# A separate input for the GLU columns, an interleaved forget gate, and earlier ring slots in a two-layer decoder step

**Profiler page.** One profiled execution on the slowest core, in us unless ns is written; L12 is line 12 of the kernel. 1 busy time (PEld: TensorE's weight loads), 2 busy tenths in 40 slices (PEclk: granted clock), 3 DMA queues, 4 the chain that ended last, 5 costly groups with the idle time before them and its releaser, 6 DMA issues.

```text
span 365.1 us, 6352 instructions; the slowest of 8 cores (360.1 to 365.1 us)
## 1 busy us (share of the span) xinstructions
PE 352.2 (96%) x2642; PEld 244.0 (67%) x2642; DVE 216.0 (59%) x368; ACT 179.3 (49%) x251; POOL 32.9 (9%) x46
## 2 busy tenths in 40 slices
PE   8999999799979999999999999999999999999995
PEld 8889785578766557888888888887764443444332
DVE  1597969999696646998877869878321101110001
ACT  2573733173465848999879767678220222100000
POOL 5000591050410000000000000000000000000000
PEclk9999999999999999999999999999999999999999
DMA  7989998831995149999999999999999999999981
GB/s 208 274 289 334 336 236 243 255 98 48 313 303 161 59 169 280 337 340 348 349 332 354 343 342 343 333 325 355 343 341 347 339 337 349 333 337 339 308 307 51
DMA packets 17213, 104.42 MB, mean 286 GB/s; under 512 B 2336, under 2 KB 3688, under 8 KB 5664
## 3 DMA queue, kind: packets, MB, share of 16 engines
q1 hardware_dynamic: 14688, 98.49, 80.9%
q0 software_dynamic: 1520, 4.40, 4.4%
q10 hardware_dynamic: 976, 1.11, 1.1%
HBM read 102.57 MB, written 1.14 MB: 284 GB/s over the span
## 4 chain that ended last, share of the span: by engine, by line
PE 67%; DMA 18%; DVE 8%; ACT 2%; issue 2%; SPq 1%; DVEq 0%; ACTq 0%
DMA w_raw<-in_w 18%; PE ps L809 14%; PE ps L539 11%; PE ps L541 11%; PE ps L540 11%; PE ps L815 7%; DVE w_lo L1322 2%; PE ps L798 2%; DVE conv L1408 2%; PE ps L532 1%; PE ps L658 1%; PE ps L909 1%; DVE soft L1500 1%; PE ps L851 1%; PE ps L691 1%
## 5 line engine op out<-in xcount | busy, mean ns | idle before, releaser
L1322 DVE TENSOR_TENSOR w_lo<-w_raw,w_hi 128x2048 fp32r<-128x2048 f32 x44 | 98.8, 2285 | 11.0 <-ACT w_hi L1026 11.0
L1026 ACT ACTIVATE w_hi<-w_raw 128x2048 fp32r<-128x2048 f32 x44 | 82.8, 1913 | 19.7 <-DMA w_raw<-in_w 13.8
L539 PE MATMUL ps<-w_hi,x_hi 128*128 128x512 f32 x96 | 38.9, 405 | 1.3 <-DVE w_lo L1322 1.0
L541 PE MATMUL ps<-w_hi,x_lo 128*128 128x512 f32 x96 | 38.0, 396 | 0.0
L540 PE MATMUL ps<-w_lo,x_hi 128*128 128x512 f32 x96 | 38.0, 395 | 0.0
L1408 DVE SCALAR_TENSOR_TENSOR conv<-glu,vec,conv 128x128 f32<-128x128 f32 x120 | 36.7, 373 | 0.0
L809 PE MATMUL ps<-w_raw,a_f 128*32 128x512 f32 x256 | 30.5, 594 | 0.5 <-DMA w_raw<-in_w 0.5
L1668 DVE COPY a_f<-ps 128x384 f32<-128x384 f32 x8 | 4.1, 553 | 44.7 <-PE ps L853 44.7
L809 PE MATMUL ps<-w_raw,x_f 128*32 128x512 f32 x256 | 30.5, 594 | 0.0
L539 PE MATMUL ps<-w_hi,h_hi 128*128 128x512 f32 x64 | 25.8, 403 | 0.5 <-DVE w_lo L1318 0.5
L539 PE MATMUL ps<-w_hi,a_hi 128*128 128x512 f32 x64 | 25.6, 400 | 0.0
(11 more groups left out here) (256 smaller groups left out, 543.4 us busy)
## 6 DMA issues: line engine op xcount, KB each, us to landing
w_raw<-in_w SPq DMA_DIRECT2D x89, 1024.0 KB, 12.4
xT<-in_x SPq DMA_DIRECT2D x4, 512.0 KB, 8.6
cst<-in_cst SPq DMA_DIRECT2D x1, 1376.5 KB, 28.5
w_raw<-in_w SPq DMA_DIRECT2D x2, 512.0 KB, 6.3
ws<-in_ws POOLq DMA_DIRECT2D x1, 512.0 KB, 8.6
sgu_g<-in_sgu_g POOLq DMA_DIRECT2D x1, 512.0 KB, 10.1
sgu_b<-in_sgu_b POOLq DMA_DIRECT2D x1, 512.0 KB, 12.2
x<-in_xt ACTq DMA_DIRECT2D x1, 512.0 KB, 3.6
```

What stands on the lines that cost most here:

```text
L539: pe.matmul(out, hi, to_hi, start=first, stop=False)
L541: return pe.matmul(out, lo, to_hi, start=False, stop=last)
L1026: act.activation(w_hi[hi_slot[m]][:, :, :], w_raw[slot[n // 2]][:, :, :], ACT.Copy).then_inc(hi_done, 2)
L1322: dve.tensor_tensor(w_lo[slot[n // 2]][:, :, :], w_raw[slot[n // 2]][:, :, :], w_hi[hi_slot[m]][:, :, :].bitcast(F32), ALU.subtract).then_ ...
```

**Timings so far.**

| | before |
|---|---|
| median of 3 runs | 369.18 us |
| profiled execution, its own time | 367.19 us |
| its span (slowest core) | 365.1 us |
| TensorE matmul busy | 352.2 us (96%) |
| VectorE, ScalarE busy | 216.0 us (59%), 179.3 us (49%) |
| DMA bytes | 104.42 MB, mean 286 GB/s |

**Reference program.**

```python
a_in, q, k, v, logf = ab_project(hp, wi, bf, qg, kg)          # h @ w_in, split; q, k RMS-normed per head
a_out, hist_p = conformer_conv(a_in, zero_hist, cw, cb, lg, lb)  # GLU -> 31 taps -> LayerNorm -> silu
att = fox_prompt(q, k, v, jnp.cumsum(logf, axis=1))           # softmax(q k / 8 + f_q - f_k) v
xp = xp + jnp.concatenate([a_out, att.reshape(*att.shape[:2], D_B)], axis=-1) @ wo
...
mix_p, _ = chunk_spatial_gate(hp, w_in_c[o], sgu_ln_g[o], sgu_ln_b[o], w_spatial[o], b_spatial[o], w_out_c[o])
xp = xp + mix_p
...
xp = xp + sq_relu_mlp(rms_norm(xp, norm_ffn_g[layer]), w_ff_up[layer], w_ff_down[layer])
```

**Patch.** The last 158 columns of x come as an input of their own (`xg`), read ahead of the first weights; x itself follows in four parts between the first weight pairs. The forget gate runs in four parts behind GLU tiles 1, 3, 5 and 6, and the sums of squares move behind tile 6. There are 14 warming loops in place of 29, and no filling ones. The taps ahead of the key tiles are taken out and the batches between the key norms changed; the count of all taps stays. Two late ring slots join two pairs earlier. Three of eight softmax scalings move from VectorE to ScalarE, and ten loads of residuals move from ScalarE's queue to SyncE's, between weight pairs.

```diff
-JOINS = {17: AFTER_V, 18: AFTER_SCORES, 21: AFTER_SAMPLES, 22: AFTER_VALUES}
+JOINS = {17: AFTER_V, 18: AFTER_SCORES, 19: AFTER_SAMPLES, 20: AFTER_VALUES}
...
-WARM, FILL = 29, 7
+ON_ACT = (1, 3, 5)
+WARM = 14
+FORGET = (1, 3, 5, 6)
...
             sp.dma_start(vec[:, :], i["vec"]).then_inc(vec_in, 16)
-            x_tiles(0)
+            sp.dma_start(xg[:, :, :], i["xg"]).then_inc(xg_in, 16)
             first_block(0, w_first)
-            x_tiles(1)
-            x_tiles(2)
-            x_tiles(3)
             sp.dma_start(wfg[:, :, :], i["wfg"]).then_inc(wfg_in, 16)
             first_block(1, w_in[0])
+            x_tiles(0)
             weights(1)
+            x_tiles(1)
+            weights(2)
+            x_tiles(2)
+            weights(3)
+            x_tiles(3)
             sp.dma_start(pt[:, :], i["pages"].broadcast_to([P, REQ * PAGES])).then_inc(pt_in, 16)
             sp.dma_start(hist[:, :, :, :], i["hist"]).then_inc(hist_in, 16)
-            for p in range(2, BLOCKS // 2):
+            for p in range(4, BLOCKS // 2):
                 weights(p)
+                if 2 * p == B_SO - 4:
+                    sp.wait_ge(x_new, 2 * DG)
+                    sp.wait_ge(pad_done, 2)
...
-                    if b == B_GLU and k == 1:
-                        keep_warm(FILL)
...
-            def forget_gate():
+            def forget_gate(g):
                 pe.wait_ge(wf_ok, 1)
-                for k in range(KT):
+                pe.wait_ge(x_in[g], 16)
+                for k in range(2 * g, 2 * g + 2):
...
-                if j == 0:
-                    forget_gate()
-                if j == 2:
+                if j in FORGET:
+                    forget_gate(FORGET.index(j))
+                if j == 2 * CT - 2:
                     pe.wait_ge(sq_summed, KT)
...
+            def scale_head(n):
+                act.wait_ge(recip_done, ON_ACT.index(n) + 1)
+                act.activation(prob(n), prob(n), ACT.Copy, scale=soft[:, 2, n:n + 1]).then_inc(act_p_ok, 1)
...
             dve.wait_ge(r_done, 1)
-            glu_out(0)
-            glu_out(1)
+            lo_upto(B_K + 2)
             for t in range(QT):
                 rows, c = slice(SW * t, SW * t + H), slice(P * t, P * t + P)
                 it = dve.tensor_tensor(gate[:, 1, c], ps[rows, 5, 0:P], r_b[rows, c], ALU.mult)
             it.then_inc(fg_scaled, 1)
-            glu_half(0)
-            taps(2)
-            lo_upto(B_K + 2)
+            glu_out(0)
+            glu_out(1)
             glu_out(2)
-            taps(4)
             glu_out(3)
             lo_upto(B_Q)
+            glu_half(0)
             glu_half(1)
-            taps(4)
...
-            for t, (first, then, block) in enumerate(((4, 4, B_Q), (4, 4, B_V + 2), (4, 4, B_V + 4), (4, 14, B_V + 4))):
+            for t, (first, then, block) in enumerate(((2, 4, B_Q), (4, 2, B_V + 2), (2, 2, B_V + 4), (0, 10, B_V + 4))):
                 sum_heads(t)
                 taps(first)
                 norm_heads(t)
                 lo_upto(block)
                 taps(then)
```

More of the change, by code:

```diff
@@ L278, in build @@
         x_in = [sem(f"x_in{g}") for g in range(4)]
-        xt_in, vec_in, cst_in, wfg_in, hist_in = sem("xt_in"), sem("vec_in"), sem("cst_in"), sem("wfg_in"), sem("hist_in")
+        xt_in, xg_in, vec_in, cst_in, wfg_in, hist_in = sem("xt_in"), sem("xg_in"), sem("vec_in"), sem("cst_in"), sem("wfg_in"), sem("hist_in")
         pt_in, lf_in, kc_in, vc_in, sgu_in = sem("pt_in"), sem("lf_in"), sem("kc_in"), sem("vc_in"), sem("sgu_in")
@@ L296, in build @@
         v_ok = sem("v_ok")
-        s_done, max_done, exp_done, p_ok = sem("s_done"), sem("max_done"), sem("exp_done"), sem("p_ok")
+        s_done, max_done, exp_done, recip_done = sem("s_done"), sem("max_done"), sem("exp_done"), sem("recip_done")
+        p_ok, act_p_ok = sem("p_ok"), sem("act_p_ok")
         p_turned, p_copied, pv_done, pv_ok = sem("p_turned"), sem("p_copied"), sem("pv_done"), sem("pv_ok")
@@ L421, in _, with residual @@
             sp.dma_start(vec[:, :], i["vec"]).then_inc(vec_in, 16)
-            x_tiles(0)
+            sp.dma_start(xg[:, :, :], i["xg"]).then_inc(xg_in, 16)
             first_block(0, w_first)
-            x_tiles(1)
-            x_tiles(2)
-            x_tiles(3)
             sp.dma_start(wfg[:, :, :], i["wfg"]).then_inc(wfg_in, 16)
             first_block(1, w_in[0])
+            x_tiles(0)
             weights(1)
+            x_tiles(1)
[3 more added lines that the diff above has]
+            x_tiles(3)
             sp.dma_start(pt[:, :], i["pages"].broadcast_to([P, REQ * PAGES])).then_inc(pt_in, 16)
             sp.dma_start(hist[:, :, :, :], i["hist"]).then_inc(hist_in, 16)
-            for p in range(2, BLOCKS // 2):
+            def residual(dst, src, at, width):
+                sp.dma_start(dst, src.rearrange("p (g c) -> p g c", g=DG)[:, :, at:at + width]).then_inc(packed_in, 16)
+            for p in range(4, BLOCKS // 2):
                 weights(p)
+                if 2 * p == B_SO - 4:
+                    sp.wait_ge(x_new, 2 * DG)
+                    sp.wait_ge(pad_done, 2)
+                    for t in range(2):
+                        residual(x_p[OWN * t:OWN * t + OWN, :, 0:QG], x1[OWN:P, :], QG * t, QG)
+                    sp.dma_start(fold[:, :, :], i["fold"]).then_inc(fold_in, 16)
+                elif B_SO - 2 <= 2 * p <= B_SO + 4:
+                    j = p - (B_SO - 2) // 2
+                    for r in range(REQ):
+                        at = SW * j + NQ * r
+                        residual(x_p[at:at + NQ, :, QG:XW], x1[GAP * r:GAP * r + NQ, :], P * j, P)
                 if 2 * p == B_K + 2:
@@ L667, in turn_p @@
             def turn_p(n):
-                pe.wait_ge(p_ok, n + 1)
+                if n in ON_ACT:
+                    pe.wait_ge(act_p_ok, ON_ACT.index(n) + 1)
+                else:
+                    pe.wait_ge(p_ok, n + 1 - sum(m < n for m in ON_ACT))
                 if n == 0:
@@ L1029, in _ @@
             act.preload_act_table_set("natural_log_exp_and_others")
[L1030 to L1034, removed]
-            act.wait_ge(vec_in, 16)
-            for k in range(KT):
-                act.activation(h_hi[:, k, :], xT[:, k, :], ACT.Copy, scale=vec[:, V_MIX[0] + k:V_MIX[0] + k + 1])\
-                   .then_inc(hh_done, 1)
+            act.wait_ge(vec_in, 16)
+            for g in range(4):
+                act.wait_ge(x_in[g], 16)
+                for k in range(2 * g, 2 * g + 2):
+                    if k >= SQ:
+                        act.wait_ge(sq_summed, k - SQ + 1)
+                    act.activation(sq[:, k % SQ, :], xT[:, k, :], ACT.Square).then_inc(sq_done, 1)
+                for k in range(2 * g, 2 * g + 2):
+                    act.activation(h_hi[:, k, :], xT[:, k, :], ACT.Copy, scale=vec[:, V_MIX[0] + k:V_MIX[0] + k + 1])\
+                       .then_inc(hh_done, 1)
             def rsqrt(dst, src, scale, bias, done):
@@ L1047, in _ @@
             rsqrt(r_b[:, :], ps[:, 7, :], 1.0 / D, eps[:, 0:1], r_done)
+            hi_upto(B_K + 2)
             act.wait_ge(row_e, 1)
             rsqrt(row_r[:, :], row_eps[:, 0:QT], 1.0 / RMS_EPS, 0.0, row_ok)
+            hi_upto(B_Q)
             for c in range(CT):
[L1051 to L1054, removed]
                 act.wait_ge(glu_read, c + 1)
@@ L1138, in _ @@
                                accum_out=soft[:, 1, n:n + 1]).then_inc(exp_done, 1)
+                if n - 1 in ON_ACT:
+                    scale_head(n - 1)
             def copy_p(n):
@@ L1234, in _ @@
             norm_x(1, B_DOWN0, 4 * GB)
[L1235 to L1242, removed]
             act.wait_ge(x_r, 2)
@@ L1266, in _ @@
             hi_upto(B_SO)
[L1267 to L1270, removed]
             gated_out(0)
@@ L1326, in _ @@
             dve.wait_ge(vec_in, 16)
[L1327 to L1331, removed]
+            dve.wait_ge(xg_in, 16)
+            for k in range(KT):
+                dve.tensor_scalar(xg[:, k, :], xg[:, k, :], column(V_MIX[0] + k), None, ALU.mult).then_inc(xg_done, 1)
+            dve.wait_ge(wfg_in, 16)
+            dve.tensor_tensor(wfg[:, :, :], wfg[:, :, :],
+                              vec[:, V_MIX[0]:V_MIX[0] + KT].rearrange("p (k a) -> p k a", a=1).broadcast_to([P, KT, SW]), ALU.mult)\
+               .then_inc(wf_ok, 1)
             def summed(k):
@@ L1340, in summed @@
                     dve.tensor_tensor(sq_sum[:, :], sq_sum[:, :], sq[:, k % SQ, :], ALU.add).then_inc(sq_summed, 1)
[L1342 to L1352, removed]
             def split_h(k):
-                dve.wait_ge(xg_done, k + 1)
                 dve.wait_ge(hh_done, k + 1)
@@ L1358, in split_h @@
                                          in1=h_hi[:, k, :].bitcast(F32), op0=ALU.mult, op1=ALU.subtract).then_inc(hl_done, 1)
-            dve.wait_ge(fg_done, 1)
-            for k in range(KT):
-                split_h(k)
+            for g in range(4):
+                for k in range(2 * g, 2 * g + 2):
```

(13 more changed lines are left out.)

**Effect.** The kernel now needs 2.4% more time.

The changed kernel takes 375.85 us (374.95 to 376.75, 4 runs), the kernel before 368.75 us in the same comparison; the ratio is 1.0237 with a 95% interval of 1.0199 to 1.0275. Ratios here compare executions in the usual, fast state alone, so they are not the quotients of the medians beside them, which take in a few slow ones. The changed kernel is slower, by about 7 us, and 0.35 us above the top of the range; whether by more than 2% the interval just leaves open. The profiled execution took 374.95 us, its span on the slowest core is 373.1 us.

What follows compares the result with a forecast made beforehand. It took TensorE's in-order program as the limit, early shifts reaching the end almost one for one. Keys +2.0, transpose wait -2.0, taps +4.7, scalings -1.0, tighter scores -1.0 made +2.7 us: 371.5 us forecast, range 365.5 to 375.5.

Steps and rivals of the forecast that it cites:

- 26 taps, 7.0 us, less 2.34 us to spare: 4.7 us reach TensorE: Convolution behind the softmax: 26 moved taps cost VectorE 7.0 us, 2.34 us fit its spare time, 4.7 us delay TensorE.
- What the wait costs: TensorE's channel sums, waiting for the last tap: priced at 4.7 us, with no term for slower matmuls behind it.
- The keys come 2 us later because the weights land later: Key tiles: the new input, about 0.65 MB, stands ahead of weight pair 4; keys at about 36 us, 2 us lost.
- The scores start when they did: Start of the scores: keys 2 us later and a removed key transpose wait of 1.99 us cancel, so no shift.
- The wait of the last key transpose goes, 1.99 us back: Last key transpose: fewer taps between the key norms remove its 1.99 us wait, counted as 2 us back.
- Three softmax scalings on ScalarE give 1 us of VectorE's time back, and tighter scores up to 1 us more: Softmax: three scalings of 0.49 us leave VectorE, returning about 1 us; tighter scores return up to 1 us more.
- The ring slots taken earlier shorten nothing while TensorE is the limit: Weight loads for the tail: two extra slots bring weights forward and cover the tail, but gain no time.

**Why the prediction was wrong.**

The prediction was 371.5 us, 365.5 to 375.5, within 2% of before; measured were 375.85 us, 1.0237 times the time before. It looked for the loss in the right place, but three of its steps failed: that the scores would start when they did, that a wait costs its idle time alone, and that the softmax would give 2 us back. (Its sum, +2.7 us on 369.18, is 371.9 and not 371.5, which changes nothing in this.)

**The main cause is the 26 taps of the convolution that moved behind the softmax.** Put alone into the kernel before, they make it 1.78% slower (377.90 against 370.79 us), as much as the whole change in a later comparison (1.83%). TensorE's channel sums wait 4.58 us for the last tap, and that wait is the same on most cores whether the first 40 us are ordered as changed or as before. VectorE waits for the scores ahead of it either way, and begins the taps behind the softmax 12.2 us after the scores start (12.6 on one core). The taps are not the only place of the loss. A second one is the front, which is the order of the loads, of the sums of squares and of VectorE's and ScalarE's work up to the keys. With the new front kept, putting the taps back gave 1.0133, and the last key transpose then waited 3.24 us for VectorE; with the taps kept late, putting the front back gave 1.0177; only both together gave 0.9996. This fits VectorE's work ahead of the last tap as the limit, more than this one wait.

- *26 taps, 7.0 us, less 2.34 us to spare: 4.7 us reach TensorE.* Right in kind and size: 4.58 us on all eight cores in the profile of the changed kernel.
- *What the wait costs.* A step that failed: the sum took the wait as idle time only. The granted clock was 0.66 of full in the ten microseconds from 120 us, and eight channel sums took 2.08 us in place of 1.16. With filling matmuls in the wait they took 1.16, and the stretch to the output projection 8.51 us in place of 10.26: 1.75 us that the sum lacked. The Trainium skill, TensorE: Matmul & The Clock Gate, section "What's actually happening", says that the array is held at half its clock after idling, until activity frees it; the trace agrees, with 0.50 granted from 124 to 128 us behind the wait of 4.58 us.
- *The keys come 2 us later because the weights land later.* The weights did, at 33.1 us in place of 30.5 in the median, and on most cores their split began within 0.7 us of that. The keys came only 1.0 us later, since before they had stood behind the GLU on TensorE and not behind the weights. On the slowest core the split waited longer, to 35.38 us, for the statistic of x.
- *The scores start when they did.* The step with the largest miss: they started 2.9 us later, where the sum had zero. The second pair of key weights now stood behind four GLU outputs on VectorE, which come late because the statistic of x does. TensorE waited 2.24 us for that pair (before: at most 0.53) and on five of eight cores ran on at half clock; the key products took 26.2 us in place of 22.8 (differences of medians).
- *The wait of the last key transpose goes, 1.99 us back.* It went. But 1.99 us was the slowest core's; the median of the eight was 1.04.
- *Three softmax scalings on ScalarE give 1 us of VectorE's time back, and tighter scores up to 1 us more.* They gave almost nothing. VectorE begins the taps behind the softmax 12.21 us after the scores, and 12.37 in the kernel before with the late taps alone, where it does all eight scalings: 0.16 us. From the scores to the first transposed probabilities six of eight cores took 9.5 us before, and all of them about as much after. The slowest core, from which the credit was read, took 11.0 us before; one other was like it (11.2).
- *The ring slots taken earlier shorten nothing while TensorE is the limit.* Right: with the old slots the ratio was 1.0192, with the new ones 1.0183; from the first MLP product to the last matmul it is 227.6 us before and after.

In medians: +2.9 us ahead of the scores, -0.2 in the softmax, +3.5 at the channel sums (the wait of 4.58, less what some cores had lost there before: three of them ran 1.6 us longer at half clock), +1.75 behind them, together 8.0 us at the output projection.

What stays open: which part of the front (the parts of x between the weights, the place of the sums, or VectorE's order) costs the 1.4% that show once the taps are early; it was put back only as a whole.

**What to carry to other kernels.**

When filling work is taken away from an engine's early gaps, count where it falls: the order of the program is fixed, so idle time that the engine has elsewhere does not take the work in, and here all 26 taps fell ahead of a wait of TensorE. Put a price on a TensorE wait that includes slow matmuls behind it (1.75 us here), read from the granted clock. Take credits from all cores, not from the slowest one, whose extra waits may be its own; and undo suspected parts together as well as one by one, since two places of one loss hide each other.

**What was not expected of the hardware.**

Batches of four taps, which take 1.1 us, took up to 4.72 us on VectorE while GpSimd built the forget terms. After the change, VectorE and then GpSimd:

```profile
53.56 3.73 DVE L1417 SCALAR_TENSOR_TENSOR conv<-glu,vec,conv 128x128 f32<-128x128 f32 x4
...
53.04 1.29 POOL L501 TENSOR_TENSOR f_k<-gate,f_k 8x512 fp32r<-8x512 f32 x1
55.26 1.89 POOL L506 TENSOR_TENSOR f_q<-cst,fq_hi 8x1024 fp32r<-8x1024 f32 x1
```

Before it was 4.72 us from 51.76 us on, again beside GpSimd's `f_q`. The Trainium skill, SBUF — State Buffer, section "SBUF: two separate sides", says that a VectorE operation with two inputs in SBUF and a GpSimd operation that reads SBUF lock each other out for a whole instruction; the trace fits that: one tap ran from 55.26 to 57.29 us beside the `f_q` operation from 55.26 to 57.15, and a tap takes about a third of a microsecond elsewhere. No run here moves one of the two away.

A short wait was enough for the slower clock in some places and not in others, and its length alone does not tell them apart. After the change the same wait of 2.24 us ahead of the second pair of key weights was followed by half the clock on five cores and by the full clock on three. Windows behind it, core 3 and then core 1, whose waits ended at 43.11 and 42.2 us (busy time of TensorE, its weight loads, VectorE, ScalarE and GpSimd, then the granted clock, DMA share and GB/s):

```profile
44.00:46.00 2.00, 2.00 (x6) 1.54 (x5) 1.83 (x9) 1.94 (x4) 1.56 (x2) 0.50 1.00 348
44.00:46.00 2.00, 2.00 (x10) 1.64 (x9) 1.79 (x9) 1.97 (x3) 1.73 (x2) 1.00 1.02 328
```

Before the change, the clock stayed at 1.00 to 76 us behind the wait of 1.99 us that the slowest core had at its last key transpose, while another core fell to 0.50 from 70 to 72 us behind one of 2.04. Three cores fell to half clock behind two waits of 0.94 and 0.83 us at the transposed probabilities, and three others with the same waits did not.
